# Two groups of products of a trunk layer computed by Strassen's scheme

### What does this kernel compute?

```python
def trunk_layer(x, cond, lw, lam_init, ctx=None):
    ...
    oa = diff_attention(...)      # ends with rmsnorm(o, g_sub) * (1.0 - lam_init)
    od, s_f, s_b = bidir_gated_delta(...)
    oc = dense_attention(...)     # neighborhood_attention for the sample
    ob = gated_head_norm(od, zb, lw['g_onorm'])
    merged = (jax.nn.sigmoid(ga) * (oa @ lw['w_br_a'])
              + jax.nn.sigmoid(gb) * (ob @ lw['w_br_b'])
              + jax.nn.sigmoid(gc) * (oc @ lw['w_br_c']))
    x = x + gt1 * (merged @ lw['w_out'])
    h2 = rmsnorm(x, lw['g_norm2']) * (1.0 + sc2) + sh2
    x = x + gt2 * expert_choice_ffn(h2, ...)
    return x, new_ctx
```

### Which lines change?

The sample and prompt columns of a branch half (512 x 512 weights, 640 tokens) are split in two by two blocks, and so are the halves of the output product (1024 x 512 weights, 512 sample tokens). Seven block products, in Winograd's form of Strassen's scheme, take the place of eight; each has 320 tokens (branches) or 256 (output) and half the depth. The sums of the weight blocks, and for the branches those of the token blocks, are made on GpSimd; those of `merged` on VectorE. Products that build on the one before are accumulated in its PSUM bank with no restart. For a branch ScalarE copies each bank out, VectorE adds what is missing and applies the gate; for the output product VectorE adds from PSUM, times gt1, straight to `xT`. The second half of `xT` comes back from DRAM only when the branches are done, since the sums lie there until then. The prompt's output product stays as it was.

```diff
...
+SUB_AT = [(0, 1, 1), (1, 0, 0), (1, 0, 1), (1, 1, 0)]
...
-        brs, brsp = at(15360, (2, TS)), at(16384, (H, TP))
-        xtmp, xtmpp = at(0, (2, TS)), at(2 * TS, (2, H, TP))
+        csum = [at(o, (2, T)) for o in (15360, 25088)]
+        cp2, cu3, cq4 = at(16640, (TH,)), at(26368, (TH,)), at(16960, (TH,))
+        bsum = [[a[:, 2 * TH * i:2 * TH * i + 2 * TH].rearrange("p (k t) -> p k t", k=2) for i in range(4)]
+                for a in (xflat[:, H * T:2 * H * T], at(19968, (4 * T,)), xflat[:, H * T:2 * H * T])]
+        TQ = TS // 2
+        osum = [at(NS - 4 * TQ * (i + 1), (4, TQ)) for i in range(4)]
...
+                def sum_up(kind, i, out, x, y, op, behind=None):
+                    if behind:
+                        pool.wait_ge(sig["summed"], task_done(l, behind, i))
+                    pool.tensor_tensor(out, x, y, op).then_inc(sig["summed"], 1)
...
+                def br_sums(b):
+
+                    src = dict(a=oaT, b=obT, c=ocT)[BRANCHES[b]]
+                    b11, b12 = [src[:, 0:2, TH * i:TH * i + TH] for i in range(2)]
+                    b21, b22 = [src[:, 2:4, TH * i:TH * i + TH] for i in range(2)]
+                    t1, t2, t3, t4 = bsum[b]
+                    if b == 0:
+                        pool.wait_ge(sig["delta_turned"], H * (l + 1))
+                        pool.wait_ge(sig["scores_computed"], NA * (2 * l + 2))
+                    elif b == 1:
+                        pool.wait_ge(sig["attn_out"], 2 * NPV * (l + 1))
+                        pool.wait_ge(sig["sub_summed"], l + 1)
+                    else:
+                        pool.wait_ge(sig["sub_scaled"], H * (l + 1))
+                        pool.wait_ge(sig["unit_computed"], br_part(l, BRANCHES[1], 0, 0, 0))
+                    sum_up("bt3", b, t3, b22, b12, ALU.subtract)
+                    sum_up("bt1", b, t1, b12, b11, ALU.subtract)
+                    sum_up("bt2", b, t2, t3, b11, ALU.add, "bt3")
+                    sum_up("bt4", b, t4, b21, t2, ALU.subtract, "bt2")
+
+                def br_weights(b, half):
+
+                    c = chunk_no(l, "br" + BRANCHES[b], half)
+                    slot, loaded = slot_of(c)
+                    a11, a12, a21, a22, s1, s2, s3, s4 = br_blocks(ring[slot])
+                    pool.wait_ge(sig[f"chunk{slot}_loaded"], 16 * loaded)
+                    i = 2 * b + half
+                    sum_up("bs1", i, s1, a21, a22, ALU.add)
+                    sum_up("bs3", i, s3, a11, a21, ALU.subtract)
+                    sum_up("bs2", i, s2, s1, a11, ALU.subtract, "bs1")
+                    sum_up("bs4", i, s4, a12, s2, ALU.subtract, "bs2")
+
+                def wo_weights(half):
+
+                    slot, loaded = slot_of(chunk_no(l, "wo", half))
+                    a11, a12, a21, a22, s1, s2, s3, s4 = wo_blocks(ring[slot], half)
+                    pool.wait_ge(sig[f"chunk{slot}_loaded"], 16 * loaded)
+                    if half:
+                        pool.wait_ge(sig["merged_ready"], 12 * (l + 1))
+                    else:
+                        pool.wait_ge(sig["unit_computed"], br_part(l, "a", 0, 0, 0))
+                    sum_up("ws1", half, s1, a21, a22, ALU.add)
+                    sum_up("ws2", half, s2, s1, a11, ALU.subtract, "ws1")
+                    if half == 0:
+                        pool.wait_ge(sig["unit_computed"], unit_no(l, "wo"))
+                    sum_up("ws3", half, s3, a11, a21, ALU.subtract)
+                    sum_up("ws4", half, s4, a12, s2, ALU.subtract, "ws2")
...
+                for b in range(3):
+                    br_sums(b)
+                    for half in range(2):
+                        br_weights(b, half)
+                for half in range(2):
+                    wo_weights(half)
...
+                def part(n, r, x, y, m):
+
+                    bank = begin(n)
+                    kk, cols = x.shape[1], y.shape[2]
+                    for k in range(kk):
+                        last = mm(bank[:, 0:cols], x[:, k, tile_t(m)], y[:, k, :], start=r in (0, 1, 3) and k == 0,
+                                  stop=k == kk - 1, skip_group_check=r not in (0, 1, 3))
+                    used(last)
+
+                def seven(a11, a12, a21, a22, s1, s2, s3, s4, b11, b12, b21, b22, t1, t2, t3, t4):
+
+                    return ((a11, b11, 0, 0), (a12, b21, 0, 0), (s2, t2, "s2", "t2"), (s1, t1, "s1", "t1"),
+                            (s3, t3, "s3", "t3"), (s4, b22, "s4", 0), (a22, t4, 0, "t4"))
+
+                def quarters(v, k2, t2):
+
+                    return [v[:, k2 * i:k2 * i + k2, t2 * j:t2 * j + t2] for i in range(2) for j in range(2)]
+
+                pe.wait_ge(sig["probs_copied"], NA * (2 * l + 2))
+                pe.wait_ge(sig["late_emptied"], 5 * (2 * l + 2))
+                for b, s in enumerate(BRANCHES):
                     for half in range(2):
                         if s == "a" and half == 0:
                             pe.wait_ge(sig["sub_scaled"], H * (l + 1))
-                        first = s == BRANCHES[0] and half == 0
-                        if first:
-                            pe.wait_ge(sig["probs_copied"], NA * (2 * l + 2))
-                        project(l, "br" + s, half, dict(a=oaT, b=obT, c=ocT)[s], kk=H,
-                                after=(lambda j: weigh(H - 1) if j == 0 else None) if first else None)
-                        if s == BRANCHES[0] and half == 0:
+                        c = chunk_no(l, "br" + s, half)
+                        chunk_in(c)
+                        blocks = br_blocks(ring[slot_of(c)[0]])
+                        parts = seven(*blocks, *quarters(dict(a=oaT, b=obT, c=ocT)[s], 2, TH), *bsum[b])
+                        for g in range(2):
+                            for r, (x, y, w, t) in enumerate(parts):
+                                if w:
+                                    pe.wait_ge(sig["summed"], task_done(l, "b" + w, 2 * b + half))
+                                if t:
+                                    pe.wait_ge(sig["summed"], task_done(l, "b" + t, b))
+                                part(br_part(l, s, half, g, r), r, x, y, g)
+                                if (b, half, g, r) == (0, 0, 0, 0):
+                                    weigh(H - 1)
+                        if b == 0 and half == 0:
                             sub_sums()
                 wo = []
-                for u in range(KD):
-                    half, m = u // 4, u % 4
-                    if m == 0:
-                        wo.append(chunk_in(chunk_no(l, "wo", half)))
-                    bank = begin(wo_unit(l, half, m))
-                    for k in range(KD):
-                        if u == 0 and k in (0, 4, 5, 6, 7):
-                            pe.wait_ge(sig["merged_ready"], 30 * l + (25 if k == 0 else 23 + k))
-                        last = mm(bank[:, :], wo[half][:, k, m * P:(m + 1) * P], merged[:, k, 0:TS],
-                                  start=k == 0, stop=k == KD - 1)
-                    used(last)
-                    if u == 4:
-                        pe.wait_ge(sig["mod2_ready"], 2 * l + 2)
-                        mm(W[0][:, 96:96 + 2 * NE], ones[:, :], wsum.rearrange("p g e -> p (g e)"), start=True, stop=True)
-                        pe.wait_ge(sig["x_added"], XADDS * l + 4)
-                        router_rows(0, W[2], slice(0, TS), 0)
+                for half in range(2):
+                    wo.append(chunk_in(chunk_no(l, "wo", half)))
+                    blocks = wo_blocks(ring[slot_of(chunk_no(l, "wo", half))[0]], half)
+                    parts = seven(*blocks, *quarters(merged[:, :, 0:TS], 4, TQ), *osum)
+                    for g in range(2):
+                        for r, (x, y, w, t) in enumerate(parts):
+                            if half == 0 and g == 0 and r < 2:
+                                pe.wait_ge(sig["merged_ready"], 12 * l + (10, 12)[r])
+                            if w:
+                                pe.wait_ge(sig["summed"], task_done(l, "w" + w, half))
+                            if t:
+                                pe.wait_ge(sig["parts_added"], 40 * l + dict(t1=31, t3=38, t2=39, t4=40)[t])
+                            part(wo_part(l, half, g, r), r, x, y, g)
...
+                        for q in range(2):
+                            i = 12 * l + 2 * g + q
+                            c = csum[i % 2]
+                            for r, dst in enumerate((c[:, 0, 0:TH], cp2, c[:, 0, TH:T], c[:, 1, TH:T], cu3, cq4, c[:, 1, 0:TH])):
+                                if r == 0 and i >= 2:
+                                    act.wait_ge(sig["merged_ready"], i - 1)
+                                if i and r in (1, 4, 5):
+                                    act.wait_ge(sig["parts_added"], parts_done(i - 1, {1: 1, 4: 2, 5: 3}[r]))
+                                emptied(a_(dst, unit(br_part(l, s, half, q, r))[:, 0:TH], ACT.Copy))
```

(156 more changed lines are left out.)

30 lines of the change are left out of this document (14 added, 16 removed).

### Where does the old version spend its time?

The page is one execution under the profiler, slowest core; times in us unless marked ns, Lnnn a source line. Parts: engine busy times, 40 slices in busy tenths (PEclk is TensorE's granted clock), DMA queues, the critical chain, the costliest instruction groups (busy, mean ns, idle before and its releaser), DMA issues.

```text
span 3052.9 us, 49631 instructions
## 1 busy us (share of the span) xinstructions
PE 2976.9 (98%) x21706; PEld 1615.5 (53%) x21706; DVE 1260.3 (41%) x2404; ACT 628.3 (21%) x1421; POOL 444.3 (15%) x558
## 2 busy tenths in 40 slices
PE   7999999999998999999999999999999989999998
PEld 3554667766545444444455546677565454444443
DVE  4459743365344121221254696443744332122123
ACT  3141002244323000000032410112534230000001
POOL 0011007621001000000100100265210010000000
PEclk9999999999999999999999999999999989999999
DMA  6245422432334999999941553334224359999996
GB/s 267 111 156 192 158 104 96 160 132 75 141 152 159 407 395 400 404 395 396 377 175 56 191 183 136 128 100 162 100 75 162 128 210 404 401 404 395 397 401 262
DMA packets 99928, 698.17 MB, mean 229 GB/s; under 512 B 11466, under 2 KB 22774, under 8 KB 64384
## 3 DMA queue, kind: packets, MB, share of 16 engines
q1 hardware_dynamic: 72928, 616.59, 51.3%
q0 software_dynamic: 20736, 62.80, 6.9%
q10 hardware_dynamic: 6048, 15.62, 1.4%
HBM read 619.97 MB, written 74.99 MB: 228 GB/s over the span
## 4 chain that ended last, share of the span: by engine, by line
PE 94%; ACT 2%; DMA 2%; DVE 1%; issue 1%; ACTq 0%; DVEq 0%; POOLq 0%
PE unit L1696 14%; PE unit L1099 12%; PE work L1699 11%; PE unit L1179 7%; PE work L1696 7%; PE unit L1145 7%; PE unit L1157 5%; PE unit L1198 4%; PE unit L1554 4%; PE unit L1089 3%; PE unit L1136 2%; PE work L1343 1%; PE work L1113 1%; PE work L1366 1%; PE unit L1195 1%; DMA ring<-in_w_ada 1%
## 5 line engine op out<-in xcount | busy, mean ns | idle before, releaser
L2743 DVE SCALAR_TENSOR_TENSOR arena<-work,arena 32x256 f32<-32x256 f32 x128 | 61.7, 482 | 536.5 <-PE work L1699 535.1
L1696 PE MATMUL unit<-ring,arena 128*32 128x512 f32 x2112 | 244.4, 604 | 3.4 <-DVE arena L2731 3.4
L1145 PE MATMUL unit<-hT,ring 128*128 128x512 f32 x512 | 225.3, 593 | 0.0
L1099 PE MATMUL unit<-hT,ring 128*128 128x512 f32 x512 | 222.2, 592 | 0.0
L2213 ACT ACTIVATE arena<-work 128x512 f32<-128x512 f32 x32 | 19.1, 597 | 822.4 <-PE work L1714 822.4
L1699 PE MATMUL work<-ring,arena 128*32 128x256 f32 x3072 | 183.8, 380 | 2.4 <-DVE arena L2731 2.4
L1052 POOL DMA_INDIRECT moe_sum<-arena,slotu x30 | 43.2, 1440 | 942.8 <-DVE arena L2748 942.8
L1099 PE MATMUL unit<-arena,ring 128*128 128x512 f32 x384 | 167.9, 593 | 1.6 <-ACT arena L1802 0.9
L1099 PEld LDWEIGHTS unit<-hT,ring 128*128 128x128 f32 x512 | 96.2, 190 | 115.8 <-issue 115.5
L1145 PEld LDWEIGHTS unit<-hT,ring 128*128 128x128 f32 x512 | 95.0, 190 | 109.3 <-issue 109.3
L1696 PEld LDWEIGHTS unit<-ring,arena 128*32 128x32 f32 x2112 | 70.1, 112 | 149.5 <-issue 143.8
(11 more groups left out here) (465 smaller groups left out, 4667.5 us busy)
## 6 DMA issues: line engine op xcount, KB each, us to landing
ring<-in_w_e_up SPq DMA_DIRECT2D x64, 2048.0 KB, 17.8
ring<-in_w_in SPq DMA_DIRECT2D x32, 2048.0 KB, 10.1
arena<-in_w_e_gate SPq DMA_DIRECT2D x32, 2048.0 KB, 16.2
arena<-in_w_e_down SPq DMA_DIRECT2D x32, 2048.0 KB, 19.1
xT<-in_w_e_gate SPq DMA_DIRECT2D x30, 2048.0 KB, 16.2
ring<-in_w_e_down SPq DMA_DIRECT2D x30, 2048.0 KB, 16.8
ring<-in_w_ada SPq DMA_DIRECT2D x24, 2048.0 KB, 9.5
arena<-spill SPq DMA_DIRECT2D x18, 1280.0 KB, 7.1
```

The costliest lines, as they stand in the source:

```text
L1099: last = mm(bank[:, :], w[:, k, m * P:(m + 1) * P], src[:, k, 0:TS], start=k == 0, stop=k == kk - 1)
L1145: last = mm(bank[:, :], w[:, k, m * P:(m + 1) * P], hT[:, k, 0:TS], start=k == 0, stop=k == KD - 1)
L1696: last = mm(big[SLOTP * c:SLOTP * c + SLOTP, :], x[:, s0:s0 + SLOTP], w[:, kk, 512 * (c // 2):512 * (c // 2) + 512], start=k == 0, stop=k ...
L2743: STT(y[SLS:SLS + SLOTP, 256 * c:256 * c + 256], W[5][r, 0:256], gpro[r, e:e + 1], gatep[r, :], ALU.mult, ALU.mult)
```

### How fast was the old version?

| | before |
|---|---|
| time, median of 3 runs | 3049.33 us (3048.85 to 3055.17) |
| profiled execution, span | 3052.9 us |
| TensorE busy | 2976.9 us (98%) |
| VectorE busy | 1260.3 us (41%) |
| ScalarE busy | 628.3 us (21%) |
| GpSimd busy | 444.3 us (15%) |
| chain that ended last: TensorE | 94% |

### What was expected?

TensorE was taken as the bound, its columns setting the time. The sum 41 - 22 - 4 - 3 = 12 us gained gave likeliest 3037 us, range 3012 to 3050.

### What happened to the run time?

New time over old: 1.0154, so slower.

The changed kernel takes 3097.72 us (3097.27 to 3099.05, 4 runs) against 3049.74 us for the kernel before, measured beside it: ratio 1.0154, 95% interval 1.014 to 1.0169, or 48 us slower. The time lies outside the range, on the side that was given a chance of 0.1.

A forecast was written before the change was run, and what follows sets the result against it.

The forecast's parts named there:

- the side that was given a chance of 0.1: Whole kernel: slower than the kernel before, chance 0.10, against 0.80 for faster and 0.10 for within 0.2%.
- The gain: Branch and output products on TensorE: smaller blocks save 27 us and 14 us, together 41 us.
- about 2 us a layer: Start of the output products: they begin behind the last merge and two VectorE sums, about 2 us a layer.
- The third branch: Third branch's products: TensorE waits for late scaled heads and seven GpSimd sums, about 11 us a layer, 22 in all.
- ScalarE's term: ScalarE's square roots between evacuations: about 1.5 us a layer, 3 us in the sum.
- GpSimd sums were forecast to be in time: First branch: its sums can start some 9 us ahead of its products and should be in time.
- The prediction's way to the other side: Output products: each of 224 parts waits 0.15 us for its evacuation, 34 us more, and the time ends at 3071 us.

### Why was the prediction wrong?

**The gain was sized rightly.** The prediction gave 41 us for seven products of smaller blocks in place of eight, by their columns alone. In the trace of the changed kernel an undisturbed group of seven branch products takes 7.54 us, so that the branches of two layers save 27 us (2 x (6 x 17.31 - 12 x 7.54) = 26.8). Of the output products' 224 instructions a layer 32 undisturbed ones take 6.91 us from start to start, 48.4 us for all against 55.0 us before, which saves 13 us in two layers. 40 us in all were there to be had.

**The main cause of the slowdown is the block sums on GpSimd:** with them cut to one column (so that their values are missing), and all else kept, the kernel took 3050.1 us, ratio 1.0001 to the kernel before, so that the whole 48 us was gone. They cost in two ways. First by their own time where they stand right ahead of a product: the third branch's heads are scaled late, and the seven sums behind the scaling held TensorE up for 9.4 us a layer. Second by what they take from VectorE. Beside them a 1024 element sum of VectorE took 3.25 us instead of 1.23 us; with GpSimd's sums for the second output half moved some 17 us later, and VectorE's program as it was, it took 1.22 us and the kernel lost 21 us of its excess. The kernel with the sums cut was still no faster than the kernel before: 29 us of waits on VectorE and ScalarE stayed, and TensorE's busy time fell by 32 us where the columns give 40.

**The step that failed is "about 2 us a layer" at the start of the output products.** It counted a last merge and two sums at their lone times, and nothing for what GpSimd's sums take from VectorE beside them. The trace shows 5.65 us of wait for the merge and 10.41 us for the first evacuation, 16.1 us a layer, 32 us in all. Three things were left out. One is that work which nobody was waiting for, the preparation of the router's weights, stands in VectorE's queue between the last sums and the first evacuation: moved behind it, 15 us of the excess came off. The second is GpSimd's work for the second output half, released by the same last merge and hence beside exactly that chain. With both moved, 29 us came off and 18.9 us of excess remained. The third is GpSimd's last two sums for the first half, which run beside the last merge itself: its two operations took 3.21 and 3.51 us instead of 1.49 each, and the wait for it was 5.65 us a layer with the full sums and 1.9 us with the sums cut.

**The low clock was no term of the sum.** Behind each longer wait the granted clock was lower for a few microseconds: 0.50 behind the wait of 9.4 us, which is 1.2 GHz, so that twelve instructions took 5.84 us instead of 3.39. Added up in layer 0 (1.8 + 1.5 + 2.5 + 1.9 + 2.0 before rounding) that is 9.6 us, about 19 us in two layers. TensorE's busy time says the same: it fell by 20.6 us and not by 40.

**The third branch was foreseen:** the prediction let TensorE wait 11 us a layer there, 3 for the last scaled head and the rest for seven GpSimd sums behind it; 3.8 + 9.4 = 13.2 us were measured. An earlier place for these sums is no remedy by itself: with them made ahead of the scalings (from another branch's tokens) only 9 us came off, since they then slowed VectorE's merges and TensorE waited 6.2 us for ScalarE instead.

**ScalarE's term was too small.** The prediction gave 1.5 us a layer for square roots between evacuations, and the waits at such places came to 2.4 us. At the first branch, whose GpSimd sums were forecast to be in time and were, TensorE waited another 2.7 us a layer for ScalarE, which makes the squares of branch a's heads (four, 2.62 us) ahead of the first evacuation. The profile puts this wait down to GpSimd; with GpSimd's sums cut it was as long. That makes 5.0 us a layer.

**The prediction's way to the other side was not what happened.** It let every one of the 224 products of the two layers wait 0.15 us for its evacuation. In undisturbed stretches they run without a wait.

Added up for two layers: 40 us gained, 68.3 us of waits against 1.7 before, 19 us of low clock, which leaves 46 us of loss. The two profiled executions differ by 42.9 us (3095.8 and 3052.9), the medians by 48; the differences of a few microseconds are not accounted for.

The Trainium skill, page "SBUF — State Buffer", section "Who interferes with whom", states that a VectorE instruction with two SBUF inputs contends with a GpSimd instruction that reads SBUF, that the shared port pair is an exclusive lock with the order of issue deciding who blocks, and that a VectorE instruction with at most one SBUF input, outside the two-port modes, does not contend. The runs agree: the two-input sums went from 1.23 to 3.25 us, 2.0 us more, a little less than one GpSimd sum (2.35 us alone), and the one that started just ahead of GpSimd's took 1.23 us, while the reciprocal, with one input, took 4.15 us beside GpSimd and 4.14 without it.

### What carries over to other kernels?

Fewer columns on a full TensorE are worth what the columns say only if every operand and every evacuation still comes in time; look for the places where the product waits for what was made last, and price the whole queue of the engine that must empty the first bank there, with work that is not urgent included. Sums given to GpSimd are not free for VectorE: price each two-input VectorE instruction beside them at its lone time plus up to one GpSimd sum, and do not release them with the event that starts VectorE's most urgent chain. Count the clock: here waits of 2.7 to 10.4 us on TensorE mostly cost another 1.5 to 3 us behind them. And where a profile puts a wait down to one of several engines, look whether what was needed of that engine had ended long before.

### What did the runs show of the hardware?

A VectorE evacuation that adds a PSUM bank to SBUF took 0.48 us for 256 elements while GpSimd's 1024 element sums (2.35 us each) ran beside it, as long as without them. Products of two SBUF operands were slowed up to ninefold (0.28 to 2.40 us for 128 elements); each of the two ended 0.15 us behind a GpSimd sum (916.08 behind 915.93, 918.42 behind 918.27). One tensor operand alone did not protect every instruction: in the first branch a VectorE tensor by scalar operation of 256 elements took 1.64 us beside GpSimd's token sums, and 0.35 us with these cut to one column.

How long TensorE waited did not alone decide its clock. Behind a wait of 3.88 us (GpSimd's sums cut) 32 instructions took 10.14 us, and behind one of 1.87 us (the router's weights moved as well) 8.95 us, with a granted clock of 0.50 at first. Behind waits of 2.09 us (GpSimd's sums for the second half moved) and 0.66 us (the router's weights moved too) they took 7.14 us at a granted clock of 1.00, although the eight products ahead of either wait had run at 0.50.
